# A recurrent layer's tile loop: the state's product with a added to G v in one PSUM bank, and the first level of a triangular inverse done on its 32x32 blocks alone

**Profile.** The page is one execution under the profiler, slowest core; times in us unless marked ns, Lnnn a source line. Parts: engine busy times, 40 slices in busy tenths (PEclk is TensorE's granted clock), DMA queues, the critical chain, the costliest instruction groups (busy, mean ns, idle before and its releaser), DMA issues.

```text
span 1920.4 us, 31359 instructions
## 1 busy us (share of the span) xinstructions
PE 1845.5 (96%) x12463; PEld 1759.1 (92%) x12463; DVE 1041.3 (54%) x1297; ACT 477.7 (25%) x829; POOL 497.8 (26%) x302
## 2 busy tenths in 40 slices
PE   5999999999999979999989899999999999999998
PEld 5999999888999978888878899999999999999998
DVE  5977514777569846667768665454445544400000
ACT  4222224444321124444521222122221222100000
POOL 2222222222224310011112232322332233343322
PEclk9999999999999989999999899999999999999999
DMA  4122231344675693355454243333333222473221
GB/s 176 66 88 74 81 90 45 124 143 153 202 207 169 191 268 84 99 150 139 130 168 158 85 164 113 110 131 110 110 110 127 90 95 77 160 294 105 78 88 48
DMA packets 172495, 244.72 MB, mean 127 GB/s; under 512 B 60112, under 2 KB 129408, under 8 KB 171392
## 3 DMA queue, kind: packets, MB, share of 16 engines
q1 hardware_dynamic: 124744, 150.90, 25.2%
q10 hardware_dynamic: 47656, 92.46, 14.0%
HBM read 173.26 MB, written 88.87 MB: 136 GB/s over the span
## 4 chain that ended last, share of the span: by engine, by line
PE 84%; DVE 9%; issue 2%; DMA 2%; SPq 2%; ACT 1%; ACTq 0%; DVEq 0%
PE bank L2032 53%; PE bank L2573 13%; PE bank L2116 4%; PE bank L2138 2%; PE bank L2301 2%; PE bank L2492 1%; PE bank L2283 1%; PE bank L2052 1%; DVE gq L1621 1%; DVE nsum L1361 1%; PE bank L2184 1%; PE bank L2389 1%; DVE ob L1668 1%; PE bank L2249 1%; DVE qrt L1380 1%
## 5 line engine op out<-in xcount | busy, mean ns | idle before, releaser
L2032 PE MATMUL bank<-ahi,whi 128*128 128x344 f32 x1776 | 574.9, 324 | 0.7 <-ACT vst L868 0.6
L2032 PE MATMUL bank<-ahi,wlo 128*128 128x344 f32 x1776 | 568.1, 320 | 0.0
L2032 PE MATMUL bank<-alo,whi 128*128 128x344 f32 x1776 | 567.5, 320 | 0.0
L734 POOL TENSOR_SCALAR whi<-wraw 128x1024 fp32r<-128x1024 f32 x130 | 151.1, 1162 | 1159.9 <-PE bank L2032 811.5
L2032 PEld LDWEIGHTS bank<-ahi,whi 128*128 128x128 f32 x1776 | 334.3, 188 | 10.8 <-issue 8.4
L2032 PEld LDWEIGHTS bank<-alo,whi 128*128 128x128 f32 x1776 | 334.2, 188 | 1.5 <-issue 1.4
L2032 PEld LDWEIGHTS bank<-ahi,wlo 128*128 128x128 f32 x1776 | 334.2, 188 | 0.0
L736 POOL TENSOR_TENSOR wlo<-wraw,whi 128x1024 fp32r<-128x1024 f32 x130 | 319.9, 2461 | 10.8
L1958 DVE TENSOR_TENSOR ug<-bank,nrs 128x344 f32<-128x344 f32 x132 | 68.0, 516 | 231.0 <-PE bank L2032 230.0
L2573 PE MATMUL bank<-hhi,whi 128*128 128x344 f32 x528 | 168.2, 320 | 1.7 <-DVE yst L2015 1.1
L2573 PE MATMUL bank<-hhi,wlo 128*128 128x344 f32 x528 | 168.0, 319 | 0.0
(11 more groups left out here) (332 smaller groups left out, 3037.5 us busy)
## 6 DMA issues: line engine op xcount, KB each, us to landing
wraw<-in_wst SPq DMA_DIRECT2D x136, 512.0 KB, 3.5
hloT<-hlo_st ACTq DMA_DIRECT2D x22, 516.0 KB, 2.8
hlo<-hloT ACTq DMA_DIRECT2D x22, 516.0 KB, 9.8
gT<-stage ACTq DMA_DIRECT2D x16, 516.0 KB, 3.6
nq<-nqs SPq DMA_DIRECT2D x16, 512.0 KB, 3.4
nq<-nq SPq DMA_DIRECT2D x16, 512.0 KB, 4.6
out_qkT<-stage ACTq DMA_DIRECT2D x12, 516.0 KB, 2.9
gring<-gT ACTq DMA_DIRECT2D x12, 516.0 KB, 4.0
```

Of the source, the lines that this page charges most:

```text
L734: nc.gpsimd.tensor_scalar(whi[:, s], wraw[:, s], 1.0, 0.0, ALU.mult, ALU.add).then_inc(sem("w_hi"), 1)
L2032: last = pe.matmul(out[:, 0:PC], wpart[a][:, s, k], by[b][:, k, n * PC:(n + 1) * PC], start=(k == 0 and (a, b) == (0, 0)), stop=(k == KD - ...
```

**Old kernel.**

| what | value |
|---|---|
| time, median of 3 runs | 1927.76 us (1921.32 to 1929.58) |
| profiled execution: its own time / span | 1922.29 us / 1920.4 us |
| PE, DVE, ACT, POOL busy over the span | 96%, 54%, 25%, 26% |
| loop over eight tiles, about 678 to 966 us: PE busy of 288 us | 268.48 us |
| the same, DVE, ACT and POOL busy | 189.09, 122.59 and 27.04 us |
| stretch 678 to 714 us (tile 0): PE busy, granted clock | 26.70 us, 0.95 |
| stretch 714 to 752 us (tile 1): PE busy, granted clock | 36.20 us, 0.87 |
| PE idle ahead of L2320 in the loop, for the load of `nq` | 8.9 us |

**Computes.**

```python
def step(S, inp):
    r_t, w_t, k_t, v_t, na_t, nb_t = inp
    sa = jnp.einsum('bhij,bhj->bhi', S, na_t)
    S = S * w_t[:, :, None, :] + sa[..., None] * nb_t[:, :, None, :] + v_t[..., None] * k_t[:, :, None, :]
    return S, jnp.einsum('bhij,bhj->bhi', S, r_t)

S, ys = lax.scan(step, wkv0.astype(f32), seq)
```

**Change tried.** Level one now multiplies only 32-wide blocks, DVE copies the 32x32 results into `ti` and `tt`, and POOL first copies the diagonal blocks there from `tb`. The product `p1` and the transposed a (`atm`) are gone: a S is made straight from `ar` and `sm` and G v is added to it in bank 2; T is then applied to the sum once.

```diff
-                    sp.wait_ge(sem("mm_x1"), 2 * i)
-                    sp.wait_ge(sem("tt_ready1"), 2 * i - 1)
+                    sp.wait_ge(sem("mm_x1"), i)
+                    sp.wait_ge(sem("mm_join"), 3 * i)
+                    sp.wait_ge(sem("t_copied"), 2 * i)
...
+            def diagonal_blocks(i):
+
+                pool.wait_ge(sem("tb_loaded"), 16 * 8 * (i + 1))
+                if i:
+                    pool.wait_ge(sem("mm_x1"), i)
+                else:
+                    pool.wait_ge(sem("u_dve"), U_DVE.index("z_out") + 1)
+                nc.gpsimd.tensor_copy(ti[:], tb[0][:]).then_inc(sem("t_copied"), 1)
+                if i:
+                    pool.wait_ge(sem("pe_tile"), step("mm_u", i - 1))
+                pool.wait_ge(sem("t_copied"), 2 * i + 1)
+                nc.gpsimd.tensor_copy(tt[:], tb[1][:]).then_inc(sem("t_copied"), 1)
+
+            for i in range(3):
+                diagonal_blocks(i)
+                pool.wait_ge(sem("t_copied"), 2 * i + 2)
             for u in range(8, 8 * G):
+                if u % 3 == 0 and u // 3 > 2 and u // 3 < NT:
+                    pool.wait_ge(sem("qz_ready"), 2 * (u - 8))
+                    diagonal_blocks(u // 3)
+                    pool.wait_ge(sem("t_copied"), 2 * (u // 3) + 2)
                 side_by_side(u)
...
-                act.wait_ge(sem("pe_tile"), step("mm_p1", i))
-                nc.scalar.activation(p1[:], bank[2][:].rearrange("p (c t) -> p c t", c=4), ACT.Copy)\
-                    .then_inc(sem("act_tile"), 1)
...
-                nc.scalar.activation(gv[:], bank[4][:], ACT.Copy).then_inc(sem("act_tile"), 1)
+                nc.scalar.activation(gv[:], bank[2][:], ACT.Copy).then_inc(sem("act_tile"), 1)
...
-            def crossed(i, lv):
+            def crossed_blocks(i):
+
+                dve.wait_ge(sem("mm_join"), 3 * i + 1)
+                for first, second in pairs_of:
+                    src = bank[4][second, 0:RH * BL].rearrange("p (h x) -> p h x", h=RH)
+                    nc.vector.tensor_copy(xx[second, :, HD:HD + BL], src).then_inc(sem("join_ready"), 1)
+
+            def joined_blocks(i):
+
+                dve.wait_ge(sem("t_copied"), 2 * i + 1)
+                dve.wait_ge(sem("mm_join"), 3 * i + 2)
+                for first, second in pairs_of:
+                    src = bank[7][second, 0:RH * BL].rearrange("p (h x) -> p h x", h=RH)
+                    nc.vector.tensor_copy(ti[second, :, first], src).then_inc(sem("join_ready"), 1)
+                dve.wait_ge(sem("t_copied"), 2 * i + 2)
+                dve.wait_ge(sem("mm_join"), 3 * i + 3)
+                for q, (first, second) in enumerate(pairs_of):
+                    src = bank[2][0:BL].rearrange("p (h q x) -> p h q x", h=RH, q=2)[:, :, q]
+                    nc.vector.tensor_copy(tt[first, :, second], src).then_inc(sem("join_ready"), 1)
+
+            def crossed(i):
 
                 for g in range(2):
                     hs = slice(4 * g, 4 * g + 4)
-                    dve.wait_ge(sem(f"mm_x{g}"), 2 * i + lv + 1)
-                    if lv:
-                        nc.vector.tensor_copy(xx[lower, hs, upper], bank[(4, 7)[g]][lower].rearrange("p (h t) -> p h t", h=4)[:, :, upper])\
-                            .then_inc(sem(f"x_ready{g}"), 1)
-                        continue
-                    TT_(xx[:, hs], bank[(4, 7)[g]][:].rearrange("p (h t) -> p h t", h=4),
-                        C("lvl", lv * P).unsqueeze(1).broadcast_to([P, 4, P]), ALU.mult).then_inc(sem(f"x_ready{g}"), 1)
-
-            def joined(i, lv):
+                    dve.wait_ge(sem(f"mm_x{g}"), i + 1)
+                    nc.vector.tensor_copy(xx[lower, hs, upper], bank[(4, 7)[g]][lower].rearrange("p (h t) -> p h t", h=4)[:, :, upper])\
+                        .then_inc(sem(f"x_ready{g}"), 1)
+
+            def joined(i):
                 for g in range(2):
                     hs = slice(4 * g, 4 * g + 4)
-                    if lv == 0:
-                        dve.wait_ge(sem(f"mm_t{g}"), i + 1)
-                        TT_(ti[:, hs], tb[0][:, hs], bank[(4, 7)[g]][:].rearrange("p (h t) -> p h t", h=4), ALU.add)\
-                            .then_inc(sem(f"t_ready{g}"), 1)
-                    dve.wait_ge(sem(f"mm_tt{g}"), 2 * i + lv + 1)
-                    if lv:
-                        nc.vector.tensor_copy(tt[upper, hs, lower], bank[2 + g][upper].rearrange("p (h t) -> p h t", h=4)[:, :, lower])\
-                            .then_inc(sem(f"tt_ready{g}"), 1)
-                        continue
-                    TT_(tt[:, hs], tb[1][:, hs], bank[2 + g][:].rearrange("p (h t) -> p h t", h=4), ALU.add)\
+                    dve.wait_ge(sem(f"mm_tt{g}"), i + 1)
+                    nc.vector.tensor_copy(tt[upper, hs, lower], bank[2 + g][upper].rearrange("p (h t) -> p h t", h=4)[:, :, lower])\
                         .then_inc(sem(f"tt_ready{g}"), 1)
 
...
+            dve.wait_ge(sem("tb_stored"), 32)
+            nc.vector.memset(xx[:], 0.0).then_inc(sem("zeroed"), 1)
...
-            def crossed(i, lv, t):
+            def crossed_blocks(i):
+                if i == 0:
+                    pe.wait_ge(sem("zeroed"), ZEROED.index("crossed") + 1)
+                for h in range(RH):
+                    for first, second in pairs_of:
+                        last = pe.matmul(bank[4][second, h * BL:(h + 1) * BL], nq[0][:, h, second], tb[0][:, h, first],
+                                         start=True, stop=True)
+                last.then_inc(sem("mm_join"), 1)
+
+            def joined_blocks(i):
+
+                pe.wait_ge(sem("join_ready"), 6 * i + 2)
+                for h in range(RH):
+                    for first, second in pairs_of:
+                        last = pe.matmul(bank[7][second, h * BL:(h + 1) * BL], tb[1][:, h, second], xx[:, h, HD:HD + BL],
+                                         start=True, stop=True)
+                last.then_inc(sem("mm_join"), 1)
+                pe.wait_ge(sem("turned"), 3 * i + 1)
+                for h in range(RH):
+                    out = bank[2][0:BL, h * HD:(h + 1) * HD].rearrange("p (q x) -> p q x", q=2)
+                    both = tb[1][:, h].rearrange("p (q b x) -> p q b x", q=2, b=2)[:, :, 1]
+                    last = pe.matmul(out, xx[:, h, HD:HD + BL], both, start=True, stop=True)
+                last.then_inc(sem("mm_join"), 1)
+
+            def crossed(i, t):
+                pe.wait_ge(sem("join_ready"), 6 * i + 4)
                 for g in range(2):
-                    if lv:
-                        pe.wait_ge(sem(f"t_ready{g}"), i + 1)
                     for h in range(4):
-                        if lv:
-                            last = pe.matmul(bank[(4, 7)[g]][lower, h * P:h * P + HD], nq[0][upper, 4 * g + h, lower],
-                                             t[upper, 4 * g + h, upper], start=True, stop=True)
-                        else:
-                            last = pe.matmul(bank[(4, 7)[g]][:, h * P:(h + 1) * P], nq[0][:, 4 * g + h], t[:, 4 * g + h],
-                                             start=True, stop=True)
+                        last = pe.matmul(bank[(4, 7)[g]][lower, h * P:h * P + HD], nq[0][upper, 4 * g + h, lower],
+                                         t[upper, 4 * g + h, upper], start=True, stop=True)
                     last.then_inc(sem(f"mm_x{g}"), 1)
 
-            def joined(i, lv, t):
-
+            def joined(i, t):
+
+                pe.wait_ge(sem("join_ready"), 6 * i + 6)
                 for g in range(2):
-                    pe.wait_ge(sem(f"x_ready{g}"), 2 * i + lv + 1)
-                    if lv == 0:
-                        for h in range(4):
-                            last = pe.matmul(bank[(4, 7)[g]][:, h * P:(h + 1) * P], t[:, 4 * g + h], xx[:, 4 * g + h],
-                                             start=True, stop=True)
-                        last.then_inc(sem(f"mm_t{g}"), 1)
-                        pe.wait_ge(sem("turned"), 4 * i + 1 + g)
-                    else:
-                        pe.wait_ge(sem(f"tt_ready{g}"), 2 * i + 1)
+                    pe.wait_ge(sem(f"x_ready{g}"), i + 1)
                     for h in range(4):
-                        if lv:
-                            last = pe.matmul(bank[2 + g][upper, h * P + HD:(h + 1) * P], xx[lower, 4 * g + h, upper],
-                                             t[lower, 4 * g + h, lower], start=True, stop=True)
-                        else:
-                            last = pe.matmul(bank[2 + g][:, h * P:(h + 1) * P], xx[:, 4 * g + h], t[:, 4 * g + h],
-                                             start=True, stop=True)
+                        last = pe.matmul(bank[2 + g][upper, h * P + HD:(h + 1) * P], xx[lower, 4 * g + h, upper],
+                                         t[lower, 4 * g + h, lower], start=True, stop=True)
                     last.then_inc(sem(f"mm_tt{g}"), 1)
 
             def rwkv(i, before=True):
```

(62 more changed lines are left out.)

**Estimate beforehand.** TensorE was taken to bound the loop, busy 268.48 of 288 us. From 1927.8 us, plus 25 us at the loop's start, minus 14 us over seven tiles, came 1939 us, range 1925 to 1950.

**Effect.** New time over old: 1.0103, so slower.

The changed kernel takes 1945.02 us (median of five runs, 1942.14 to 1952.72); the kernel before takes 1927.42 us beside it. The ratio is 1.0103, with a 95% interval of 1.0069 to 1.0137: slower by about 1%. The profiled execution took 1952.72 us, the longest of the five, with a span of 1950.6 us.

A forecast was written before the change was run, and what follows sets the result against it.

The forecast's parts named there:

- the order of GpSimd's program: Start of the loop: diagonal copies behind two weight splits delay tile 0's level-two copy some 34 us; 25 us are left.
- tile 1's wait for its load: Before tile 1: TensorE's 8.9 us wait for the load is slack that takes up part of the 34 us delay.
- The saving of the other tiles: Seven tiles: TensorE saves 1.5 to 3 us in each, counted as 2 us a tile, 14 us in all.
- the slow clock: Start of the loop: TensorE's slow clock after idle time moves from tile 1 to tile 0 and adds little.
- The 32-wide products: Level one in each tile: 80 records at 45 to 65 ns, 3.6 to 5.2 us.
- The strongest other way: 32-wide products paired at 30 ns; 4 to 5 us saved per tile, all on the chain; tile 0 loses 23: 1917 us.

**Why the prediction was right.**

The prediction was 1939 us, in a range of 1925 to 1950 us, slower by over 0.5% as the likeliest case. Measured were 1945.02 us, 1.0% slower.

**The main cause is the order of GpSimd's program, as predicted.** GpSimd must copy the diagonal blocks before tile 0's inverse can be joined, and in its program these copies stand behind two weight splits whose load lands only at 712 us. TensorE had used the same blocks at 680.50 us, so they were there, and still the copy ran only at 719.23 us, right behind the second split; TensorE stood 35.99 us for it. With these copies moved ahead of the splits and nothing else changed the kernel took 1916.84 us, 28.2 us less (26 us by the ratios to the kernel before). With the same wait put into the kernel before, and none of the change, it took 1952.65 us, 26.0 us more than the 1926.69 us beside it. The prediction had put 25 us for it.

The Trainium skill, Perfetto Trace Analysis, section Tensor Engine Instruction, calls ScalarE, VectorE and GpSimd "strict FIFO". The trace agrees: the copy, whose blocks TensorE had read 39 us earlier, started 0.06 us after the end of the second split.

**That tile 1's wait for its load takes up part of the loss was right.** Before, TensorE stood 8.87 us ahead of tile 1; in the changed kernel this wait is gone, and with the copies moved ahead of the splits it is back, 9.48 us. That takes the 36 us of stop to some 27 us; tile 0 grew by a little more, 29.14 us, because its products behind the stop ran at the lower clock (the sixteen records of 64x64 products took 1.96 us, 1.14 us before).

**The saving of the other tiles was mis-sized: 14 us forecast, 6 to 10 us measured.** The forecast counted 2 us a tile over seven tiles. With the copies ahead of the splits the kernel is 9.9 us under the kernel before by the medians and 6.4 us by the ratio of 0.9967, whose interval gives 1.3 to 11.6 us. That the forecast lies near this is in part luck, for two errors worked against each other: tiles 3, 4, 6 and 7, where the clock was whole, became shorter by 1.9 to 3.2 us, 2.7 us in the mean, more than the 2 us counted, and the slow clock, counted as little, took much of the whole back.

- The 32-wide products were taken for 45 to 65 ns a record. Thirty-two of them took 0.70 us, 22 ns each. In tile 3 the products of level one took 5.7 us before (1.95 us, and 3.74 us for the four runs after it) and 2.2 us with the copies ahead of the splits (0.70 and 1.49 us), so TensorE's saving was larger than forecast. The Trainium skill, TensorEngine Tiling (Array Packing), section Key Properties, says that tiles work independently and can load weights and multiply in parallel, and its section Instruction Overhead gives about 60 cycles as the least for a matmul. The trace fits the first, without proving it: the 32-wide products write two groups of output rows by turns. By the second, 32 records would take 0.80 us at 2.4 GHz, an estimate from that page; they took 0.70 us, and the measurement decides.
- Less than half of level one's part lay on the path. In tile 2, with the copies ahead of the splits, TensorE stood 2.27 us waiting for ScalarE's exponents and 1.34 us for a copy by VectorE; before, the second wait was 0.19 us and the first was not there. In the four tiles at full clock level one's shorter products gave 0.7 to 1.9 us each, of 3.5 us taken from TensorE.
- The slow clock was counted as moving from tile 1 to tile 0 and adding little. Tile 0 did run at a granted clock of 0.66 in the mean, but the clock also fell to 0.50 in later tiles. In the profiled execution of the changed kernel, the longest of its five, falls in tiles 1, 2 and 5 used up all that the other tiles had gained.
- What the lower clock is worth can be estimated. With only the product a S changed (`p1` and the transposed a taken out) and level one left whole, the kernel took 1916.14 us, as fast as with both parts and the copies ahead of the splits. But the granted clock, in the mean over the whole program and ten runs, was 0.985 there and 0.978 with both parts. Among the ten runs with both parts 0.001 of mean clock went with some 1.6 us (a straight line fitted to them), so the difference is worth some 11 us, an estimate. That is as much as level one's part gave in the four tiles at full clock, counted over eight. With products that nobody reads added in TensorE's gaps the mean clock was 0.984, and the time, 1915.28 us, no longer. So a TensorE with more gaps went with a lower clock, and filling the gaps gave most of it back. Falls came with level one left whole too, as in tile 2 when only the product a S was changed (41.32 us, with 0.60 from 788 to 796 us). Why the clock falls in one tile and not in another is not settled.

**The strongest other way fell on its second half.** It had each tile gain 4 to 5 us on the path, with tile 0 losing 23 us, for 1917 us. The products were as short as that asked (22 ns a record, where it had 30), but in the changed kernel no tile gained more than 3.2 us, three grew longer, and tile 0 lost 29.14 us.

**What to carry to other kernels.**

When work goes to an engine that is idle, look at what stands ahead of it in that engine's program, and when the last thing ahead gets its data; an idle engine that waits for a load is not free. Where the first pass of a loop overlaps the end of the stage before, give it its own place in the order. And work taken from the busiest engine counts only as far as the other engines' chain lets it: after the cut, read the new waits, and the granted clock beside them, before counting the next one.

**What the runs showed that was not expected.**

- TensorE's products of 128x32 weights by 32 columns, in two groups of output rows by turns, took 22 ns a record (32 in 0.70 us); the 64x64 products took 67 ns (16 in 1.07 us).
- Times of one kernel differ with the granted clock. Over 19 runs of the kernel before, the three with a mean clock of 0.990 took 1916.3 to 1917.8 us, and the one with 0.982 took 1931.3 us; in the changed kernel with the copies ahead of the splits it was 1913.5 us at 0.981 and 1932.1 us at 0.972. The spread is as large as the gain that was sought.
- Ten products of 128x128 per tile, 2.2 us, could be added to that kernel in TensorE's gaps and left the time as it was, 1915.28 us against 1916.84 us: tiles at full clock took 0.6 to 1.1 us more, and the mean granted clock over ten runs rose from 0.978 to 0.984.
- DVE's copies out of PSUM over 32 partitions took as long as those over 64: 424 ns for 32x256 and 427 ns for 64x256.
